# A two-layer mixture-of-experts encoder: gather indices ahead of the routing weights, sums on VectorE, two loads moved

**Profile.** The page is one execution under the profiler, slowest core; times in us unless marked ns, Lnnn a source line. Parts: engine busy times, 40 slices in busy tenths (PEclk is TensorE's granted clock), DMA queues, the critical chain, the costliest instruction groups (busy, mean ns, idle before and its releaser), DMA issues.

```text
span 1844.5 us, 48000 instructions
## 1 busy us (share of the span) xinstructions
PE 1736.1 (94%) x19916; PEld 1175.2 (64%) x19917; DVE 632.8 (34%) x1320; ACT 245.5 (13%) x457; POOL 666.8 (36%) x800
## 2 busy tenths in 40 slices
PE   6999998999999999999939999899999999999991
PEld 4576556667776777777714455566777677777760
DVE  4634344332332233332142234533322323223214
ACT  0045220001111011110102112001101111111110
POOL 0200004445554555555320000344544555555542
PEclk9999999999999999999969999999999999999996
DMA  7440044999999999999951223489999999999983
GB/s 292 113 166 1 12 194 144 322 342 385 385 387 385 359 380 387 386 380 386 370 192 69 91 103 145 163 304 330 391 387 381 371 382 386 389 386 388 385 314 105
DMA packets 106725, 527.38 MB, mean 286 GB/s; under 512 B 20720, under 2 KB 23416, under 8 KB 56736
## 3 DMA queue, kind: packets, MB, share of 16 engines
q1 hardware_dynamic: 65808, 435.58, 58.7%
q0 software_dynamic: 35488, 76.62, 16.2%
q10 hardware_dynamic: 5360, 14.20, 2.2%
HBM read 498.25 MB, written 61.60 MB: 304 GB/s over the span
## 4 chain that ended last, share of the span: by engine, by line
PE 73%; DMA 20%; issue 3%; DVE 2%; POOLq 0%; POOL 0%; ACTq 0%; ACT 0%; SPq 0%; DVEq 0%
PE ps L541 71%; DMA sum<-work 15%; DMA ring<-in_exp_w_down 2%; DMA xperm<-tokens,work 2%; PE ps L801 1%; PE ps L556 1%; DVE xres L1119 1%; DMA lnp<-in_ln_in_b 0%; DVE work L1108 0%; DVE xres L1122 0%; DMA xperm<-sum 0%; DVE work L1249 0%; POOL xperm L1533 0%; DVE work L1312 0%; ACTq L990 0%
## 5 line engine op out<-in xcount | busy, mean ns | idle before, releaser
L541 PEld LDWEIGHTS ps<-work,ring 128*64 128x64 f32 x16384 | 687.0, 139 | 99.4 <-issue 82.9
L541 PE MATMUL ps<-work,ring 128*64 128x96 f32 x16384 | 710.7, 248 | 13.2 <-DVE work L1304 10.1
L541 PE MATMUL ps<-ring,work 128*96 128x512 f32 (+1 forms) x1152 | 524.7, 600 | 1.8 <-DVE work L1312 1.8
L1533 POOL DMA_INDIRECT xperm<-tokens,work x384 | 396.0, 1031 | 188.3 <-POOL work L1528 107.5
L1552 POOL DMA_INDIRECT sum<-work x128 | 189.6, 1481 | 451.4 <-DMA sum<-work 249.5
L541 PEld LDWEIGHTS ps<-ring,work 128*96 128x96 f32 (+1 forms) x1152 | 181.5, 166 | 256.3 <-issue 242.2
L1321 DVE TENSOR_TENSOR work<-work,ps 128x192 f32<-128x192 f32 x128 | 45.4, 354 | 607.0 <-PE ps L541 455.8
L964 ACT ACTIVATE work<-ps,work 96x512 f32<-96x512 f32 x128 | 87.4, 683 | 796.9 <-PE ps L541 796.9
L1304 DVE STREAM_TRANSPOSE work<-xperm 128x768 f32<-128x768 f32 x128 | 125.0, 977 | 168.5 <-DMA xperm<-tokens,work 168.4
L541 PE MATMUL ps<-ring,xT 128*128 128x512 f32 (+1 forms) x384 | 155.4, 563 | 0.3 <-DVE xT L1462 0.3
L1517 POOL DMA_DIRECT2D tokens<-xperm x8 | 4.4, 552 | 394.2 <-ACT xperm L925 394.2
(11 more groups left out here) (135 smaller groups left out, 704.0 us busy)
## 6 DMA issues: line engine op xcount, KB each, us to landing
ring<-in_exp_w_gate SPq DMA_DIRECT2D x128, 1024.0 KB
ring<-in_exp_w_up SPq DMA_DIRECT2D x128, 1024.0 KB
ring<-in_exp_w_down SPq DMA_DIRECT2D x128, 1024.0 KB
xperm<-tokens,work POOLq DMA_INDIRECT x384
ring<-in_o_w_in SPq DMA_DIRECT2D x8, 768.0 KB
sum<-work POOLq DMA_DIRECT2D x8, 512.0 KB, 9.7
tokens<-xperm POOLq DMA_DIRECT2D x8, 512.0 KB, 2.9
xperm<-sum ACTq DMA_DIRECT2D x8, 512.0 KB, 5.2
```

The source lines that it names most:

```text
L541: return nc.tensor.matmul(o, lhsT, rhs, start=first, stop=last)
L1533: pool.indirect_dma_start(out=xg[:, u, k, :], out_offset=None, in_=xs[l].rearrange("t (a c) -> (t a) c", a=4), in_offset=bass.IndirectOffs ...
```

**Starting point.**

| what | value |
|---|---|
| median of 3 runs | 1847.99 us (1845.74 to 1848.02) |
| profiled execution, its own time | 1846.41 us |
| profiled execution, span | 1844.5 us |
| TensorE busy in the span | 1736.1 us (94%) |
| VectorE, ScalarE, GpSimd busy | 632.8, 245.5, 666.8 us |
| 633 to 800 us: TensorE busy, DMA share | 166.44 us, 1.02 |
| 250 to 301 us: TensorE busy, DMA share | 45.34 us, 0.50 |
| 910 to 990 us: TensorE busy, DMA share | 48.98 us, 0.55 |
| 1804 to 1845 us: TensorE busy, VectorE busy | 3.64 us, 21.45 us |

**Computes.**

```python
def moe_ffn(x, router_w, router_b, w_gate, w_up, w_down, sh_gate, sh_up, sh_down):
    scores = jax.nn.sigmoid((xt @ router_w).astype(jnp.float32))
    sel = scores + router_b.astype(jnp.float32)
    ...                                   # best 4 of 8 groups, then top 8 experts
    wts = jnp.take_along_axis(scores, eidx, axis=1)
    wts = wts / jnp.sum(wts, axis=-1, keepdims=True) * ROUTE_SCALE
    ...                                   # tokens sorted by expert
        xb = x_pad[toks]
        hb = jax.nn.silu(xb @ w_gate[e]) * (xb @ w_up[e])
        return (hb @ w_down[e]) * rw[:, None].astype(xb.dtype)
    ...
    routed = jax.ops.segment_sum(yb.reshape(P, D), row_tok, num_segments=T + 1)[:T]
    shared = (jax.nn.silu(xt @ sh_gate) * (xt @ sh_up)) @ sh_down
    return (routed + shared).reshape(B, S, D)

# around it, in each layer:
x = layer_norm(DEEPNORM_ALPHA * x + ffn, ln_ffn_g[i], ln_ffn_b[i])
```

**Patch.** The diff moves the arithmetic of the routing weights behind `choose` for the first four experts, splits the first slot table in a part for the token places (`places`, which the gathers need, with a semaphore `idx4_done` of its own) and a part for weights and scatter rows (`picks`), and splits one shared matmul group around the first. All later tables run both parts, with one wait more (`pi_in`) between the copy out of PSUM and its use. VectorE adds the sums of all four tiles. The loads 1 and 2 of `o_w_in` are issued with load 3, after the sum has been read back. The last expert's down projection writes PSUM banks 0 and 1, and no longer waits for the output halves of the expert before.

```diff
-            for n in range(3):
-                sp.wait_ge(down_mm, E - SLOTS + 1 + n)
-                load_owin(n)
+            sp.wait_ge(down_mm, E - SLOTS + 1)
+            load_owin(0)
             overflow_sp(sp, 0)
             sp.sem_inc(counts_read, 1)
             sp.wait_ge(acc_in[NT - 1], 16)
-            load_owin(3)
+            for n in range(1, 4):
+                load_owin(n)
...
-                shared_in(u, 0, 4).then_inc(shg_mm, 1)
...
+                shared_in(u, 0, 4, 0, 2 * P)
+                pe.wait_ge(pick_done, l * E + 4)
+                place_table(0)
+                shared_in(u, 0, 4, 2 * P, T).then_inc(shg_mm, 1)
 
                 pe.wait_ge(tab_done, l + 1)
-                slot_table(0)
+                pe.wait_ge(pi_cp, l * QUADS + 1)
+                pick_table(0)
                 shared_in(u, 1, 6).then_inc(shg_mm, 1)
...
-                down(E - 1, SLOTS - 1, False)
+                down(E - 1, SLOTS - 1, True, 0)
...
                 def tile(tt):
-                    if tt == 0:
-                        dve.wait_ge(acc_in[0], 16 * (l + 1))
-                        nc.vector.tensor_tensor(xres[:, 0, :], xres[:, 0, :], xperm[:, 0, :], ALU.add).then_inc(first_sum, 1)
-                        dve.wait_ge(first_sum, l + 1)
-                    else:
-                        dve.wait_ge(acc_sum, l * (NT - 1) + tt)
+                    dve.wait_ge(acc_in[tt], 16 * (l + 1))
+                    nc.vector.tensor_tensor(xres[:, tt, :], xres[:, tt, :], xperm[:, tt, :], ALU.add).then_inc(acc_sum, 1)
+                    dve.wait_ge(acc_sum, l * NT + tt + 1)
...
+                def places(q):
+
+                    base = l * QUADS
                     dve.wait_ge(place_mm, q + (base + 1))
...
                     nc.vector.tensor_reduce(idx4_f, place, AX, ALU.add).then_inc(placed, 1)
+                    dve.wait_ge(placed, q + (base + 1))
+
+                    nc.vector.scalar_tensor_tensor(idx4_tab[:, bass.ds(q * 4 * BLOCKS, 4 * BLOCKS)], idx4_f, 4.0,
+                                                   bc(quarter, [P, 4 * BLOCKS]), ALU.mult, ALU.add).then_inc(idx4_done, 1)
+
+                def picks(q):
+
+                    base = l * QUADS
+                    dve.wait_ge(pick_mm, q * 4 + (l * E + 4))
+                    nc.vector.tensor_copy(pi_w[0:NB, 0:24], ps[0:NB, 7, 0:24]).then_inc(pi_in, 1)
+                    dve.wait_ge(pi_in, q + (base + 1))
...
                 for b in range(4):
                     choose(b, b, True)
-                slot_table(0, True)
+                nc.vector.tensor_copy(cnt_max, idx_f[:, 0:1]).then_inc(counts_ready, 1)
+                step.done(nc.vector.tensor_tensor(rep, scores, selm, ALU.mult))
...
+                places(0)
+                step.done(nc.vector.tensor_copy(tab[:, :, :, 3], sel))
...
+                nc.vector.tensor_copy(tab[:, :, :, 5], sel).then_inc(tab_done, 1)
+                picks(0)
                 shared_mul(0)
...
                     if u == 0:
-                        pool.wait_ge(idx_done, q + (l * QUADS + 1))
+                        pool.wait_ge(idx4_done, q + (l * QUADS + 1))
...
-                for tt in range(1, NT):
-                    pool.wait_ge(acc_in[tt], 16 * (l + 1))
-                    pool.tensor_tensor(xres[:, tt, :], xres[:, tt, :], xperm[:, tt, :], ALU.add).then_inc(acc_sum, 1)
```

More of the change, by code:

```diff
@@ L260, in build @@
         place_mm, placed, row_cp = sem("place_mm"), sem("placed"), sem("row_cp")
-        pick_done, pick_mm, pi_cp, pi_mid, idx_done, idx_cp = (
-            sem(n) for n in ("pick_done", "pick_mm", "pi_cp", "pi_mid", "idx_done", "idx_cp"))
+        pick_done, pick_mm, pi_cp, pi_in, pi_mid, idx4_done, idx_done, idx_cp = (
+            sem(n) for n in ("pick_done", "pick_mm", "pi_cp", "pi_in", "pi_mid", "idx4_done", "idx_done", "idx_cp"))
         gathered = [sem(f"gathered{b}") for b in range(4)]
@@ L269, in build @@
         acc_ready, acc_in, acc_sum = sem("acc_ready"), [sem(f"acc_in{tt}") for tt in range(NT)], sem("acc_sum")
-        first_sum = sem("first_sum")
         OF = ["of_w", "of_pick", "of_pi", "of_ix", "of_gat", "of_pm", "of_tr", "of_xt", "of_gu", "of_si", "of_h", "of_dn", "of_y", "of_sc", "of_gat_dma", "of_sc_dma", "of_level"]
@@ L597, in shared_in, with pick_table, place_table, slot_table @@
                     return ins
+                def pick_table(q):
+                    for b in range(4):
+                        pe.wait_ge(pick_done, q * 4 + (l * E + b + 1))
+                        for tt in range(NT):
+                            ins = mm(ps[0:NB, 7, 6 * b:6 * b + 6], pick[:, b, tt, :],
+                                     tab[:, tt, bass.ds(q * 4 + b, 1), :].rearrange("p a c -> p (a c)"),
+                                     tt == 0, tt == NT - 1)
+                        ins.then_inc(pick_mm, 1)
+                def place_table(q):
+                    for tt in range(NT):
+                        ins = mm(ps[:, 7, 24:24 + 4 * NB], tok_all[:, tt, :], pick[:, :, tt, :], tt == 0, tt == NT - 1)
+                    ins.then_inc(place_mm, 1)
+                def slot_table(q):
+                    pe.wait_ge(idx_done, q + l * E // 4)
+                    pick_table(q)
+                    place_table(q)
                 pe.wait_ge(router_in, 32 * (l + 1))
@@ L663, in gate_up, with down @@
                         ins.then_inc(g_mm if bank == 2 else u_mm_e, 1)
-                def down(n, u, first):
+                def down(n, u, first, bank=4):
                     d = expert(slot_of(IT_EXP[l] + u))[2]
@@ L673, in down @@
                         for c in range(FC):
-                            ins = mm(ps[0:NB, 4 + hf, :], hT[:, u % 2, c, :], d[:, c, hf * 512:(hf + 1) * 512],
+                            ins = mm(ps[0:NB, bank + hf, :], hT[:, u % 2, c, :], d[:, c, hf * 512:(hf + 1) * 512],
                                      c == 0, c == FC - 1)
@@ L957, in moe, with half_out @@
                 base = l * E
-                def half_out(m, b, first):
+                def half_out(m, b, first, bank=5):
                     act.wait_ge(down_mm, m + (base + 1))
@@ L963, in half_out @@
                         act.wait_ge(scattered[b], (m - b) * 8 + 16 * (l * E // 2))
-                    nc.scalar.activation(ysb[0:NB, b, 512:1024], ps[0:NB, 5, :], ACT.Copy,
+                    nc.scalar.activation(ysb[0:NB, b, 512:1024], ps[0:NB, bank, :], ACT.Copy,
                                          scale=w_slot[0:NB, bass.ds(m, 1)]).then_inc(y_act, 1)
@@ L984, in moe @@
                 quad(QUADS - 1, False)
-                half_out(E - 1, 1, False)
+                half_out(E - 1, 1, False, 1)
                 overflow_act(act, l)
@@ L1212, in moe @@
                 step.wait()
+                dve.wait_ge(rk_mm, l + 1)
+                step.done(nc.vector.scalar_tensor_tensor(sel, ps[:, 5, 0:NT * E].rearrange("p (t e) -> p t e", t=NT), 1.0,
+                                                         selm, ALU.add, ALU.mult))
+                step.done(nc.vector.tensor_copy(cnt_tab, ps[:, 5, NT * E:(NT + 1) * E]))
+                step.done(nc.vector.tensor_reduce(idx_f[:, 0:1], ps[:, 5, NT * E:(NT + 1) * E], AX, ALU.max))
+                step.wait()
@@ new lines, in moe, with choose @@
+                step.done(nc.vector.tensor_scalar(rankm, sel, -1.0, None, ALU.add))
+                step.wait()
+                def choose(e, b, first, quads=0):
+                    if not first:
+                        dve.wait_ge(place_mm, quads + l * QUADS)
+                    nc.vector.tensor_tensor(pick[:, b, :, :], bc(rankm[:, :, bass.ds(e, 1)], [P, NT, NB]),
+                                            bc(iota.unsqueeze(1), [P, NT, NB]), ALU.is_equal).then_inc(pick_done, 1)
+                def places(q):
+                    base = l * QUADS
+                    dve.wait_ge(place_mm, q + (base + 1))
+                    nc.vector.tensor_tensor(place, ps[:, 7, 24:24 + 4 * NB].rearrange("p (a s) -> p a s", s=32),
+                                            bc(mine32.unsqueeze(1), [P, 4 * BLOCKS, 32]), ALU.mult).then_inc(pi_cp, 1)
+                    dve.wait_ge(pi_cp, q + (base + 1))
+                    nc.vector.tensor_reduce(idx4_f, place, AX, ALU.add).then_inc(placed, 1)
+                    dve.wait_ge(placed, q + (base + 1))
+                    nc.vector.scalar_tensor_tensor(idx4_tab[:, bass.ds(q * 4 * BLOCKS, 4 * BLOCKS)], idx4_f, 4.0,
+                                                   bc(quarter, [P, 4 * BLOCKS]), ALU.mult, ALU.add).then_inc(idx4_done, 1)
@@ new lines, in picks @@
+                def picks(q):
[3 more added lines that the diff above has]
+                    dve.wait_ge(pi_in, q + (base + 1))
+                    v = pi[0:NB, :, :]
+                    nc.vector.scalar_tensor_tensor(pi_idx[0:NB, :], v[:, :, 2], negslot[0:NB, :], v[:, :, 0],
+                                                   ALU.mult, ALU.add)
```

(38 more changed lines are left out.)

**Predicted.** TensorE was taken to bound the expert stages, the change acting on gaps around them: 4.2 + 4.5 + 2.8 - 0.9 = 10.6 us gives 1837.4, set to 1838.0 us for saturated DMA queues; range 1833.5 to 1842.5.

**Outcome.** New time over old: 0.9911, so faster.

| | before | after |
|---|---|---|
| median | 1848.01 us (4 runs) | 1830.99 us (4 runs, 1828.34 to 1834.80) |
| ratio after to before | | 0.9911, 95% interval 0.9890 to 0.9932 |
| profiled execution, own time | 1846.41 us | 1828.34 us |
| its span | 1844.5 us | 1826.5 us |

The kernel is faster by 17.0 us by the medians, where 10 us were forecast and 1833.5 was the low end of the range. The profiled execution is the fastest of the four, so its 18.0 us are on the high side. The two traces part the 18.0 us as follows, from events that both have. The rank product is TensorE's group of small matmuls on the mask, which starts at 279.06 us before and 278.00 us after in layer 0; expert 0 starts with its first matmul.

What follows compares the result with a forecast made beforehand.

Steps and rivals of the forecast that it cites:

- about 2.1 us are gained per layer, 4.2 together: Ahead of the experts, both layers: moving the weight arithmetic behind the indices starts the experts 2.1 us earlier per layer.
- Index copy 3.7 us earlier: Ahead of expert 0: with the weight arithmetic moved, the first index copy, at 290.06 us, comes about 3.7 us earlier.
- A new gap of 1.4 us ahead of the weight table: Ahead of expert 0: TensorE now meets a gap of about 1.4 us before the weight table.
- 298.9 us: Ahead of expert 0, layer 0: TensorE's remaining work ends near this time, after gathered rows are in by 296.3.
- The stage should shift with it: Expert stages: loads wait for TensorE, so the whole stage moves earlier with the start of the experts.
- The tail of layer 0: Last scatters of layer 0: with the two loads taken away the last one lands about 4.5 us earlier.
- The sums on VectorE: Norms: unstretched VectorE steps gain 2.8 us net after layer 0; three more adds lose 0.9 us net at the end.
- The strongest way to a slower kernel: Each of 30 later slot tables: new VectorE wait, 0.5 us each, costs 15 us, ending at 1852.4; chance of slower 0.03.

**Why the direction was right and the size too small.**

The forecast was 1838.0 us; 1830.99 us were measured, below the range of 1833.5 to 1842.5 us. The direction was right, and the earlier start of the experts and the quieter end of layer 0 were found. One term of the sum was too small by half, as it left out the clock: with the 9.6 us that were measured in place of its 4.2 us the sum of 10.6 us would have been 16.0 us, against the 16.4 us that the ratio is worth.

**The step that failed: "about 2.1 us are gained per layer, 4.2 together" ahead of the experts.** The new order alone, indices ahead of the weight arithmetic with loads, sums and last down projection as before, is worth 9.6 us (ratio 0.9948, interval 0.9932 to 0.9964). The gap of TensorE ahead of expert 0, 5 us in each layer, was priced by its length only, 2.1 us of which were to go in each layer. But behind such a gap the granted clock was 0.71 and 0.79 for the length of expert 0, and its 128 matmuls took 7.86 and 7.03 us; with the gap cut to 0.5 us the clock stayed at 1.00 and they took 5.5 us. That is 3.9 us on the path. Adding five matmuls of no use into the gap, with the gathers as late as before, showed it alone: expert 0 started no earlier, took 5.5 us at a granted clock of 1.00, and the kernel ran at 0.9968 of the time (0.9956 to 0.9979). It was to be seen in the profile of the kernel before: 7.86 us for the 128 gate and up matmuls of the first expert, 5.50 us for those of the second. The Trainium skill, page "TensorE: Matmul & The Clock Gate", section "Part 1: The HAM clock gate", says that an idle TensorE falls to 1.2 GHz and gets 2.4 GHz back only once it has been busy; the traces agree, with 7.86 us behind the gap and 5.51 us without it.

**The start itself was forecast a little short.** Index copy 3.7 us earlier: 3.9 us measured. A new gap of 1.4 us ahead of the weight table: 1.74. Expert 0 2.1 us earlier: 2.4 and 2.8 us. That expert 0 would then be bound by TensorE's own remaining work, and not by the gather, is what the rows show: TensorE waited 0.48 us more, for VectorE's transpose. The time at which that work would end, 298.9 us, doesn't follow from the forecast's own rows (301.14 less 4.99 and plus 1.4 is 297.6). Counted from TensorE's rank product, the small matmuls that start the routing tables in both traces, it ended 2.1 us later than before, which would be 298.2 us there. The rows of the forecast thus gave more than 2.1 us a layer; 2.4 and 2.8 us were measured. The early gathers are the smaller part of this start: with the gathers of the first four experts held back until the weights were ready too, all else as in the changed kernel, expert 0 still started 1.8 us earlier in each layer and ran at a granted clock of 1.00. In that kernel TensorE's own work ended 1.9 us later than before, and the rows came 2.6 us after their last issue in place of 5.0 us; why they did was not tested by itself. Holding back only these gathers gave up some 5.5 us, of which 1.6 us are the later starts of expert 0; the rest lies behind expert 0 and is not explained.

**"The stage should shift with it" held in layer 1 and was exceeded in layer 0.** From expert 1 to the last down projection layer 1 took 617.2 us before and 617.6 after. Layer 0 took 616.8 before and 611.7 after, with TensorE's waits for late slot tables down from 5.5 to 2.0 us. The early release of the later gathers isn't the cause: with those gathers waiting for the full table again the ratio stayed at 0.9911. That kernel took 1829.60 to 1830.90 us in four runs; with the gathers of the first four experts held back instead it took 1834.38 to 1838.05 us. The three kernels with both the gap closed and the first gathers early took 611.7, 612.0 and 615.2 us there; the three with the old gap 616.8, 615.3 and 615.9; the one with the gap only filled 613.6; the one with the gap nearly closed but the first gathers late 619.0. So gathers that start well ahead of TensorE seem to save it some 3 us of waits in layer 0, but each number is one execution of a stretch that scatters by 2 us where its code is the same, and this stays open.

**The tail of layer 0, forecast at 4.5 us,** is worth 4.6 us with the loads moved alone (0.9975, interval 0.9961 to 0.9990). In the trace of that kernel it is 3.1 us from the last matmul to the first add, and 2.3 us in that of the whole change; where the rest of the 4.6 us lies is not shown, and as its interval reaches from 1.8 to 7.2 us, the match with 4.5 may be luck. The scatters without loads beside them take 4.4 to 5.1 us, somewhat more than the 4.12 us of layer 1 from which they were priced; the one beside the load that stayed still takes 7.2 us.

**The sums on VectorE, forecast at 2.8 us gained in layer 0 and 0.9 lost in layer 1,** came to 2.67 and 0.63 us in the trace. Alone they gave a ratio of 0.9993 (0.9982 to 1.0004), too small to be told from nothing. Beside GpSimd's adds of two SBUF operands VectorE's steps of the same kind took 3.4 us, and 1.27 us once GpSimd was still. The Trainium skill, page "SBUF — State Buffer", section "SBUF: two separate sides", says that GpSimd and a VectorE instruction with two SBUF inputs lock one port pair against each other for a whole instruction; the runs agree with it, by these 3.4 and 1.27 us.

**The strongest way to a slower kernel that the forecast named,** the new wait in each later table on VectorE at 0.5 us each, cost nothing that can be seen. VectorE's steps for such a table did get longer, from 1.99 to 2.36 us (median, from the start of the first to the end of the last), but TensorE waited for these tables 5.5 us in layer 0 and 3.5 us in layer 1 before, 2.0 and 3.9 us after.

Main cause of the outcome: the new order of indices and weights all but closes TensorE's gap ahead of expert 0 (4.99 us before, 0.48 us after). Of about 16.4 us it brings 9.6 us, of which by the traces some 5.2 are the earlier expert 0 and 3.9 the clock that no longer falls. Moving the two loads brings 4.6 us, and the sums about 1.3 us, which can't be told from nothing. Not tried by themselves were the last down projection in its own banks, for which TensorE no longer waits 0.9 us, and the place of the shared down weights' load.

**What to carry to other kernels.**

A gap of TensorE costs more than its length when the granted clock falls behind it: compare the same group of matmuls behind the gap with its twin later on, and add the difference to the gap's price. Where the gap can't be closed, filling it with matmuls that nobody reads can pay; here it took 0.3% off. When a chain of small steps feeds a gather, split off what the gather needs, and price each part (earlier start, clock, tail, port) by itself; here the parts added up within the noise.

**What the runs showed of the hardware.**

- Two gaps of 5 us ahead of expert 0 brought the granted clock to 0.71 and 0.79 over the next 8 us; gaps of 0.5 to 1.5 us in the same place left it at 1.00. In the middle of a stage a wait of 1.23 us behind a thin stretch of small matmuls was followed by 0.80, so the length of the gap alone doesn't tell. That row, kernel after:

```profile
573.40:582.00 8.60, 8.54 (x137) 7.36 (x138) 0.61 (x2) 0.33 (x1) 3.61 (x5) 0.80 1.02 385
```

- A gather's rows were turned 2.6 us after its last issue where a 1 MB load was issued 1.06 us behind it, and 5.0 us after where that load was issued 0.14 us ahead of it. In both layers of the four kernels with the load just ahead it was 4.9 to 5.9 us, and 2.6 and 2.7 us in the one with the load behind. That the load makes the difference was not tested by itself. At the end of a layer, in the traces before and after, scatters with an add took 4.0 to 5.1 us without weight loads beside them (DMA share 0.32 to 0.46), and 5.2 to 8.9 us with them (0.66 to 1.03).
- GpSimd's add of a 128x1024 tile took about 2.6 us (three in 7.92 us), VectorE's 1.23 us.
